# Samples' latent attention: an earlier release of the page gathers, and one maximum moved ahead of a key transpose

**Trace summary.** The page is one execution under the profiler, slowest core; times in us unless marked ns, Lnnn a source line. Parts: engine busy times, 40 slices in busy tenths (PEclk is TensorE's granted clock), DMA queues, the critical chain, the costliest instruction groups (busy, mean ns, idle before and its releaser), DMA issues.

```text
span 2471.1 us, 56867 instructions
## 1 busy us (share of the span) xinstructions
PE 2415.0 (98%) x25092; PEld 2031.7 (82%) x25092; DVE 1303.7 (53%) x2825; ACT 562.2 (23%) x1237; POOL 67.9 (3%) x92
## 2 busy tenths in 40 slices
PE   8999999999999999999999999999999999999998
PEld 7999966766766778999999998667667676799998
DVE  5663553455533563766376645544555336546654
ACT  2110231134522222111121102311344222231111
POOL 0000000000000110000000000000000002000000
PEclk9999999999999999999999999999999999999999
DMA  8767572243986454666857586522559765436775
GB/s 276 244 190 248 202 254 81 71 173 143 401 310 230 156 199 137 201 208 213 252 181 230 177 273 230 195 71 71 185 186 413 295 195 193 177 106 207 237 219 159
DMA packets 260869, 505.86 MB, mean 205 GB/s; under 512 B 9808, under 2 KB 198736, under 8 KB 245648
## 3 DMA queue, kind: packets, MB, share of 16 engines
q1 hardware_dynamic: 251920, 330.77, 40.6%
q0 software_dynamic: 8704, 171.45, 19.2%
HBM read 491.89 MB, written 140.85 MB: 256 GB/s over the span
## 4 chain that ended last, share of the span: by engine, by line
PE 86%; DMA 5%; DVE 4%; ACT 2%; issue 1%; PEld 1%; another core or an unknown queue 0%; POOL 0%; SPq 0%; DVEq 0%; POOLq 0%; ACTq 0%
PE ps L803 82%; PE ps L806 4%; DMA big<-in_cache_swa_k_dram 3%; DMA ring<-in_w_in_dram 1%; DMA h<-in_cache_mla_ckv_dram,pidx 1%; DVE big L2937 1%; PEld ps L803 1%; DVE ring L2937 0%; DVE sml L3005 0%; DMA big<-in_cache_mla_krope_dram,pidx 0%; DVE reg L2258 0%; ACT reg L1996 0%; ACT reg L2135 0%; DMA ring<-in_cache_mla_krope_dram,pidx 0%
## 5 line engine op out<-in xcount | busy, mean ns | idle before, releaser
L803 PE MATMUL ps<-reg 128*128 128x160 f32 (+13 forms) x4584 | 504.9, 292 | 1.6 <-DVE reg L2337 1.6
L803 PEld LDWEIGHTS ps<-reg 128*128 128x128 f32 (+5 forms) x4584 | 445.6, 162 | 33.1 <-issue 22.8
L803 PE MATMUL ps<-reg,ring 128*128 128x160 f32 (+2 forms) x3072 | 455.6, 305 | 0.0
L803 PE MATMUL ps<-h,ring 128*128 128x320 f32 (+3 forms) x2016 | 440.7, 373 | 11.2 <-ACT h L1793 8.8
L803 PEld LDWEIGHTS ps<-reg,ring 128*128 128x128 f32 (+1 forms) x3072 | 426.3, 189 | 11.3 <-issue 0.7
L803 PEld LDWEIGHTS ps<-h,ring 128*128 128x128 f32 (+2 forms) x2016 | 322.8, 189 | 93.9 <-issue 20.8
L803 PE MATMUL ps<-ring,h 64*64 64x512 f32 (+5 forms) x2816 | 249.7, 429 | 7.8 <-ACT reg L1996 2.8
L803 PE MATMUL ps<-big,ring 128*128 128x160 f32 (+2 forms) x1824 | 199.7, 279 | 0.5
L803 PEld LDWEIGHTS ps<-big,ring 128*128 128x128 f32 (+2 forms) x1824 | 188.9, 171 | 13.2 <-issue 7.0
L803 PEld LDWEIGHTS ps<-ring,h 64*64 64x64 f32 (+2 forms) x2816 | 120.3, 136 | 65.4 <-issue 46.7
L803 PE MATMUL ps<-big,reg 32*64 32x256 f32 (+8 forms) x2144 | 128.5, 346 | 1.7 <-issue 1.7
(11 more groups left out here) (341 smaller groups left out, 2675.7 us busy)
## 6 DMA issues: line engine op xcount, KB each, us to landing
out_o_swa_k_s_dram<-in_cache_swa_k_dram POOLq DMA_DIRECT2D x16, 4080.0 KB, 15.9
out_o_swa_v_s_dram<-in_cache_swa_v_dram POOLq DMA_DIRECT2D x16, 4080.0 KB, 15.2
ring<-in_w_in_dram SPq DMA_DIRECT2D x30, 2048.0 KB, 8.9
ring<-in_f_wd_dram SPq DMA_DIRECT2D x32, 1408.0 KB, 7.1
ring<-in_f_wg_dram SPq DMA_DIRECT2D x42, 1024.0 KB, 6.2
ring<-in_f_wu_dram SPq DMA_DIRECT2D x42, 1024.0 KB, 9.3
big<-in_cache_swa_k_dram SPq DMA_DIRECT2D x32, 1024.0 KB, 8.8
ring<-in_cache_swa_v_dram SPq DMA_DIRECT2D x32, 1024.0 KB, 7.6
```

The source lines that it names most:

```text
L803: return pe.matmul(out, lhsT, rhs, start=first, stop=last, skip_group_check=True)
```

**Timings so far.**

| what | us |
|---|---|
| time, median of three runs | 2470.32 |
| span of the profiled execution | 2471.1 |
| TensorE matmul busy (share of the span) | 2415.0 (98%) |
| VectorE busy | 1303.7 (53%) |
| samples' latent attention, first layer: from the first exponential to the branch's end | about 842 to 918 |
| the same, second layer | about 2063 to 2143 |
| TensorE busy in 857:868, 868:879, 879:890, 890:901, 901:912 (11 us each) | 10.89, 10.39, 10.39, 11.00, 10.95 |
| sample 1's maximum on VectorE, first layer, with its small operations | 850.60 to 852.52 |
| gaps of TensorE before the shares of the samples, second layer, 2098 to 2120 | 0.45, 0.61, 0.61 |

**Reference program.**

```python
past_s = dict(...,
              ckv=cache_mla_ckv[l][page_table].reshape(db, past_len, KV_LORA),      # 8 x 2048 x 256
              krope=cache_mla_krope[l][page_table].reshape(db, past_len, DROPE))    # 8 x 2048 x 32
...
s = (jnp.einsum('bqhc,blc->bhql', ql, ckv_all)
     + jnp.einsum('bqhr,blr->bhql', qr, krope_all)).astype(jnp.float32) * scale
s = jnp.where(key_rows[None, :] <= rows[:, None], s, -jnp.inf)
p = jax.nn.softmax(s, axis=-1)
return jnp.einsum('bhql,blc->bqhc', p.astype(ckv_all.dtype), ckv_all)
```

**Patch.** The gather of sample b, from sample 4 on, no longer waits for a step of the scores of sample b-2; it waits only for the values of sample b-4, which was the last reader of the same buffer. On VectorE, for b = 1 alone, the first low key transpose of sample 2 moves from before the maximum of sample 1 to behind it and behind the masking of sample 2's own scores.

```diff
@@ page gathers on GpSimd, for b >= 4 @@
                     else:
 
                         pool.wait_ge(S["ml_pv"], b - 3)
-                        pool.wait_ge(S["ml_mm"], 2 * (b - 2) + 1)
@@ VectorE, ml_sample @@
                 own_scores(0)
                 for b in range(NB):
-                    low_keys(b + 1, 0)
+                    if b != 1:
+                        low_keys(b + 1, 0)
                     maximum(b)
                     if b:
                         own_scores(b + 1)
+                    if b == 1:
+                        low_keys(b + 1, 0)
                     low_keys(b + 1, 1)
                     if b >= 2:
                         result(b - 2)
```

**Predicted.** TensorE's matmuls were taken as nearly the limit in latent attention, so only its gaps could be won: 4.0 + 2.9 = 6.9 us, 2470.3 - 6.9 = 2463.4 us, range 2459.5 to 2468.5.

**Outcome.** Change in run time: +0.16%.

| | time, median | ratio to the kernel before |
|---|---|---|
| kernel before | 2470.47 us (21 runs) | |
| changed kernel | 2474.10 us (21 runs) | 1.0016, 95% interval 1.0009 to 1.0024 |

The forecast was 2463.4 us, in a range of 2459.5 to 2468.5. The profiled execution after has a span of 2472.6 us.

A forecast was written before the change was run, and what follows sets the result against it.

The forecast's parts named there:

- The step that failed: Latent attention, both layers: GpSimd starts gathers some 6 us earlier, which removes page waits and uncovers maximums; no cost counted.
- a stop of 1.86 us in the second layer: One TensorE stall in the second layer's latent attention, with no cause the forecast could name; not counted.
- sentence on the slower side: Earlier issues fall on TensorE's or VectorE's hand-overs, one 1.86 us stall per moved gather: 14.9 us lost, 2478 us; slower 0.03.
- The swap: Sample 1, each layer: maximum runs inside the page wait, exponential ends about 2.3 us earlier; 2.0 us a layer, 4.0 in all.
- The middle samples: Moved gather issues uncover the late maximum (1.94 us); two TensorE gaps of 0.61 us, three of about 0.57; 2.9 us together.
- the 6.9 of the sum: Total gain forecast over both layers: 4.0 us from sample 1's maximum plus 2.9 us from moved gather issues.
- The floor of "about 10.4 us" a sample: Latent attention: most 11 us stretches hold 10.39 to 11.00 us of matmuls, so a sample can't go much below this.
- The late pages: VectorE's 2.14 us wait for pages at 902.77 goes, but TensorE was full there, so it brings little.

**Why the prediction was wrong.**

**The main cause.** The changed kernel took 2474.10 us where 2463.4 were forecast, because a 2 MB load of weights for the kernel's third branch now runs just when TensorE needs its next block of instructions. Without its second wait, the last page gather of the first layer landed at about 890 us and not at 902.7; 7.0 us of that is TensorE's work coming earlier, the other 5.7 is against this work. In the kernel before, this gather was still moving when the load was issued (897.3), and the load moved data from 900 on; a block of TensorE's instructions had passed at 897.2. In the changed kernel the load (issued at 890.3) finds free DMA engines and moves data from 891 on. The same block of instructions started to move only at 895.3. That is 5.1 us behind the start of sample 5's share transposes; in the kernel before it moved as they started, and in the changed kernel with the load cut or held back 2.2 and 1.7 us behind. TensorE stopped for 3.01 us, and the granted clock fell to 0.50, the level of 1.2 GHz, for the 9.39 us of work behind it. The last two of the eight samples took 27.88 us and not 19.88.

Two runs show it. With only an eighth of that load, TensorE stood for 0.27 us at the same matmul, and the changed kernel took 2464.52 us. With the whole load held until sample 6's scores were done it took 2462.84 us, against 2474.10 as changed and 2470.3 before. So the collision costs the changed kernel 9.6 to 11.3 us, and with the load moved out of the way as well, the kernel is 7.5 us faster than before.

The Trainium skill, "Runtime: NRT & Kernel Launch", section "Instruction fetch mechanics", says that an engine streams its program in 16 KiB blocks over a DMA queue of its own, and that the cost of a block is mostly hidden. The trace agrees with the blocks (instruction packets of 0.02 MB), and it shows a case where the fetch isn't hidden: none came between 892.0 and 894.6 us while the weights took 91.4% of the engines, and the next one came at 895.3, in the stop.

**The step that failed** is the one that treated a transfer that ends earlier as only a gain. The forecast looked at who waits for the gather; it did not look at what the gather had held back. It had the right symptom in hand, a stop of 1.86 us in the second layer that it could name no cause for, and left it out of the sum. That stop was in the main the same collision: in the changed kernel with the load small or later, the second layer's last two samples took 19.77 us, and not 21.84 as before; in the kernel before with the small load the stop shrank to 0.89 us. The forecast also had no term for the clock. Its sentence on the slower side had this kind of stop, but eight of them, 14.9 us, and no clock; in the profile one new stop of 3.01 us and two falls of the clock were enough.

**The swap (sample 1's maximum moved ahead of a key transpose that waits for pages), forecast at 4.0 us: right in the profile, less in the time.** TensorE's wait of 2.31 us before sample 1's share transposes went. From sample 0's to sample 1's, the two layers took 9.56 and 10.39 us, and 11.94 and 12.04 before: 4.0 us. With the swap alone the kernel took 2468.28 us, 2.1 us won. Its second layer still had a stop, of 1.71 us, and a fall of the clock in sample 6, which took 13.76 us there and 12.22 in the kernel before. That accounts for 1.5 us of that profile; what kept the time from showing more isn't settled. The swap also had a gain that the forecast left out: in three of the eight profiled layers without it, a wait of 2.28 to 2.61 us for sample 1's exponential was followed by a fall of the clock, and in the eight with it there was no such wait.

**The middle samples, forecast at 2.9 us from moved gather issues: the gain came, the reason was wrong.** I read the maximum's late start (1.94 us) as caused by GpSimd issuing gathers at that time. With the old wait put back and only the swap made, GpSimd issued at the very time of a maximum, which started without waiting, and the samples took 10.15 us each. Why the maximum was late in the kernel before is not settled. Part of the 2.9 us was the luck of one profile: in a profile of the kernel before with an eighth of the weights' load, which is issued later than these samples, samples 1 to 5 of the second layer took 40.60 us and not 45.29. By sample 5 the two layers together had won 9.0 us between the two profiles, more than the 6.9 of the sum, and the same caution holds for it. The floor of "about 10.4 us" a sample was too high as well, because it came from 11 us stretches and not from samples: the middle ones took 10.15 us.

**The late pages, priced at little: right.** VectorE's waits for pages of 0.99 and 1.86 us in the kernel with the swap alone left TensorE at 10.15 us per sample.

That the kernel with the load moved came to 2462.84 us, close to the forecast of 2463.4, is partly luck: the sum has a gain whose reason was wrong, and the kernel has lost a stop that the sum left in.

**How the clock adds up.** The mean granted clock was 0.9949 over 21 runs of the changed kernel, 0.9964 over the 58 runs of the kernel before beside the experiments, and 0.9972 over the 12 runs with the later load. The difference between the last and the first, 0.0023 of 2470 us, is 5.7 us: half of the 11.3 us between those kernels. The other half I put down to the stops themselves (3.01 us and 1.92 us in the profile) and the waits behind them. The Trainium skill, "TensorE: Matmul & The Clock Gate", section "Part 1: The HAM clock gate (the "warmup" mystery)", says that the clock is gated by how busy TensorE has been, and that idling throttles it. The traces of these samples agree: the fall to 0.50 came in the stop, after 67 us of nearly unbroken work at 1.00, and not in the same dense work when the stop was absent.

What stays open: what the earlier gathers are worth by themselves, once the load is out of the way, isn't known, as the swap with the later load and the gathers' old wait was not run. Nor was the kernel before with the later load; with the small load it gained 0.8 us, so little of the 7.5 should be the load's alone. The removed wait alone took 2481.33 us, 11.0 more than before, and 2471.83 with the small load; the first had a stop of 2.09 us in sample 2 as well, and how often it comes isn't known.

**What to carry to other kernels.**

A transfer that is released earlier also lets go of whatever queued behind it. List the large transfers that follow, and ask what they will now overlap, TensorE's own instruction stream among it; a load that has slack can be held by one wait, as here until sample 6's scores are done, worth 11.3 us. Idle time put down to "issue" in the middle of a run of matmuls, at a full DMA and with an instruction packet inside it or just ahead of it, is a term of the sum and no noise. The parts of a change need not add up: the gathers alone cost 11.0 us, the swap alone won 2.1, and the two together cost 3.6 and not 8.9. Gaps of half a microsecond read from one profile may not be there in the next: take a second profile before they go into a sum.

**What the runs showed of the hardware.**

- A single stop cost more in clock than in itself: 3.01 us standing, and behind it 9.39 us of work at half the clock, by my estimate about 4.7 us more (half of 9.39).
- In eight stops for instructions in the samples' part (1.71 to 3.56 us, five kernels), TensorE went on 1.35 to 1.51 us after the end of the packet with its next instructions. Seven of these packets took 0.92 to 1.03 us, one 2.02.
- In the eight profiles, from 700 to 2400 us, TensorE stopped for 1.5 us or more 31 times; 17 of these stops, of 1.71 to 3.56 us, had the granted clock at 0.50 within 4.1 us of their start, 14 had not (1.52 to 2.49 us), so a stop of about 2 us may or may not cost the clock. Seven more falls had no such stop close ahead, in stretches that the change doesn't touch.
- A gather can delay a fetch as well: in the profile of the gathers alone TensorE stopped for 2.09 us under the gather of sample 4. In the kernel before, a block of instructions was fetched at 897.2 us under the last gather, at 94.6% of the DMA engines, and TensorE did not stop. So a full DMA alone doesn't stop TensorE; it is the moment that counts.
